# Weight matrices laid out by the host in one run per partition

## What was changed

The host reorders `w_ada`, `w_in`, `w_out`, `w_gate`, `w_up` and `w_down`, so that the 16 KB that one partition takes in one transfer are contiguous in memory, and the 128 partitions follow each other: a transfer is 2 MB in one piece. SBUF contents, the order of transfers and all waits are the same. The cached keys and values, the activations and the indirect transfers are not touched.

```diff
+    def tiles(w):
+        e, r, n = w.shape
+        return cc(w.reshape(e, r // 128, 128, n).transpose(0, 2, 1, 3)).reshape(e, 128, r // 128 * n)
+
+    def units(w):
+        return tiles(cc(w.reshape(w.shape[0], -1, 512).transpose(1, 0, 2)))
...
-        "w_ada": a["w_ada"][0], "w_in": a["w_in"][0], "w_out": a["w_out"][0], "w_pool": a["w_pool"][0],
+        "w_ada": units(a["w_ada"][0]), "w_in": units(a["w_in"][0]), "w_out": units(a["w_out"][0]), "w_pool": a["w_pool"][0],
...
-        "w_gate": a["w_gate"][0], "w_up": a["w_up"][0], "w_down": a["w_down"][0],
+        "w_gate": tiles(a["w_gate"][0]), "w_up": tiles(a["w_up"][0]), "w_down": tiles(a["w_down"][0]),
...
-                    sp.dma_start(slot[u], w_ada[:, :, ds((4 * it + u) * 512, 512)]).then_inc(w_full[u], 16)
+                    sp.dma_start(ring[:, u * U:(u + 1) * U], w_ada[ds(4 * it + u, 1), :, :].rearrange("a p n -> (a p) n")).then_inc(w_full[u], 16)
...
-                        sp.dma_start(w2, w_in[:, :, unit * 512:(unit + 1) * 512]).then_inc(s["w2_full"], 16)
+                        sp.dma_start(wbuf[:, :], w_in[unit]).then_inc(s["w2_full"], 16)
...
-                    sp.dma_start(eslot[p][i].rearrange("q (k n) -> q k n", k=k),
-                                 w[ds(e, 1), :, :, :].rearrange("a q k n -> (a q) k n")).then_inc(e_full[p][i], 16)
+                    sp.dma_start(eslot[p][i], w[ds(e, 1), :, :].rearrange("a q n -> (a q) n")).then_inc(e_full[p][i], 16)
```

More of the change, by code:

```diff
@@ L254, in _ @@
             sp.dma_start(xS[:, :, :], xT[:, :, NP:NT]).then_inc(s["x_in"], 16)
-            w_ada = d["w_ada"].rearrange("(k p) n -> p k n", p=128)
+            w_ada = d["w_ada"]
             with sp.Fori(0, 3) as it:
@@ L260, in _ @@
                     sp.wait_ge(s["ada_part"], 4 * it + u + 1)
-                    sp.dma_start(slot[u], w_ada[:, :, ds((4 * it + u) * 512, 512)]).then_inc(w_full[u], 16)
-            w_in = d["w_in"].rearrange("(k p) n -> p k n", p=128)
+                    sp.dma_start(ring[:, u * U:(u + 1) * U], w_ada[ds(4 * it + u, 1), :, :].rearrange("a p n -> (a p) n")).then_inc(w_full[u], 16)
+            w_in = d["w_in"]
             for u in range(4):
                 sp.wait_ge(s["ada_part"], 4 + 9 + u)
-                sp.dma_start(slot[u], w_in[:, :, u * 512:(u + 1) * 512]).then_inc(w_full[u], 16)
+                sp.dma_start(ring[:, u * U:(u + 1) * U], w_in[u]).then_inc(w_full[u], 16)
             sp.wait_ge(s["small"], 80)
@@ L303, in _ @@
                 batch_loads(b, None)
-            w_out = d["w_out"].rearrange("(k p) n -> p k n", p=128)
+            w_out = d["w_out"]
             sp.wait_ge(s["k_used"], 4 + NB * NCH)
             for u in range(2):
-                sp.dma_start(slot[u], w_out[:, :, u * 512:(u + 1) * 512]).then_inc(s[f"wo_full{u}"], 16)
+                sp.dma_start(ring[:, u * U:(u + 1) * U], w_out[u]).then_inc(s[f"wo_full{u}"], 16)
             sp.wait_ge(s["mixP"], 1 + 4)
@@ L315, in _ @@
             sp.dma_start(brt, d["b_route"]).then_inc(s["x_back"], 16)
-            wg = d["w_gate"].rearrange("e (k p) n -> e p k n", p=128)
-            wu = d["w_up"].rearrange("e (k p) n -> e p k n", p=128)
-            wd = d["w_down"].rearrange("e (k p) n -> e p k n", p=128)
+            wg, wu, wd = d["w_gate"], d["w_up"], d["w_down"]
             def load_expert(e, p, blk=None):
-                for i, (w, k) in enumerate(((wg, KT), (wu, KT), (wd, FF // 128))):
+                for i, w in enumerate((wg, wu, wd)):
                     if blk is not None:
                         sp.wait_ge(s[("gate_done", "gate_up", "down")[i]], blk + 1)
-                    sp.dma_start(eslot[p][i].rearrange("q (k n) -> q k n", k=k),
-                                 w[ds(e, 1), :, :, :].rearrange("a q k n -> (a q) k n")).then_inc(e_full[p][i], 16)
+                    sp.dma_start(eslot[p][i], w[ds(e, 1), :, :].rearrange("a q n -> (a q) n")).then_inc(e_full[p][i], 16)
             sp.wait_ge(s["v_used"], 8 + NB * NCH)
```

## What the kernel has to compute

```python
mod = (jax.nn.silu(c) @ w_ada + b_ada)[:, None, :]          # w_ada 1024 x 6144
h = _rmsnorm(x, g_attn_norm) * (1 + sc1) + sh1
z = h @ w_in                                                # w_in 1024 x 2048
...
y_pool = _pool_mix(u_ext, pos0, w_pool, pool_scale)
y_attn = attend(q, k, v)          # sample: over 4096 cached rows per sequence
mix = jnp.concatenate([y_pool, y_attn], axis=-1) @ w_out    # w_out 1024 x 1024
x = x + gt1 * mix
h2 = _rmsnorm(x, g_ffn_norm) * (1 + sc2) + sh2
x = x + gt2 * _hier_moe(h2, ...)
# 32 experts, two for each token; per expert
# w_gate, w_up 1024 x 512 and w_down 512 x 1024:
(jax.nn.silu(xb @ w_gate[e]) * (xb @ w_up[e])) @ w_down[e]
```

## The kernel as it stood

| | |
|---|---|
| time, median of three runs | 1244.21 us |
| span of the profiled execution | 1238.5 us |
| TensorE busy | 973.8 us (79%) |
| VectorE / ScalarE / GpSimd busy | 312.2 / 324.4 / 104.6 us |
| DMA, all queues | 418.65 MB in 210556 packets, mean 338 GB/s |
| SyncE's DMA queue (q1) | 395.05 MB in 193394 packets, 87.1% of 16 engines |
| chain that ended last | SyncE's queue 42%, PE 33%, DMA 14%, DVE 5% |
| of it, SyncE issuing expert weights (L326) | 36% |
| issue to landing, w_gate / w_up / w_down | 20.7 / 23.8 / 20.9 us (median) |

### Its profile

The page is one execution under the profiler, slowest core; times in us unless marked ns, Lnnn a source line. Parts: engine busy times, 40 slices in busy tenths (PEclk is TensorE's granted clock), DMA queues, the critical chain, the costliest instruction groups (busy, mean ns, idle before and its releaser), DMA issues.

```text
span 1238.5 us, 19550 instructions
## 1 busy us (share of the span) xinstructions
PE 973.8 (79%) x6934; PEld 489.3 (40%) x6934; DVE 312.2 (25%) x704; ACT 324.4 (26%) x971; POOL 104.6 (8%) x171
## 2 busy tenths in 40 slices
PE   5867976999986887889974987877777787787782
PEld 2322342535342352444443544434444343444442
DVE  1023312463715636540254000000000000000005
ACT  3021241637355555550141111011101111101101
POOL 0000000300000000000001111111111111111110
PEclk9677988999997987979976998889888989888995
DMA  9999999679879999998052999999999999999987
GB/s 341 387 387 318 369 273 335 245 270 367 312 267 374 349 383 349 326 387 311 1 203 103 366 397 396 396 394 395 397 397 397 393 395 397 396 396 394 395 330 237
DMA packets 210556, 418.65 MB, mean 338 GB/s; under 512 B 26513, under 2 KB 31250, under 8 KB 210514
## 3 DMA queue, kind: packets, MB, share of 16 engines
q1 hardware_dynamic: 193394, 395.05, 87.1%
q0 software_dynamic: 5424, 17.57, 3.7%
q10 hardware_dynamic: 11696, 5.50, 1.8%
HBM read 402.33 MB, written 15.74 MB: 338 GB/s over the span
## 4 chain that ended last, share of the span: by engine, by line
SPq 42%; PE 33%; DMA 14%; DVE 5%; issue 3%; ACT 3%; ACTq 0%; DVEq 0%; POOLq 0%; POOL 0%
SPq L326 36%; PE bank L1251 5%; PE bank L1298 4%; PE bank L1180 4%; DMA ring<-in_w_ada 3%; SPq L281 3%; PE bank L1172 3%; PE bank L1200 2%; PE bank L1254 2%; PE bank L1378 2%; DMA out_poolT<-uxr 2%; DMA ring<-in_w_up 2%; DMA ring<-in_kT 2%; DMA ring<-in_w_in 2%; PE bank L1129 1%
## 5 line engine op out<-in xcount | busy, mean ns | idle before, releaser
L1378 PE MATMUL bank<-ring,big 128*64 128x256 f32 x2048 | 280.3, 436 | 77.2 <-DMA ring<-in_w_gate 38.8
L1378 PEld LDWEIGHTS bank<-ring,big 128*64 128x64 f32 x2048 | 171.4, 157 | 198.4 <-issue 66.7
L1399 PE MATMUL bank<-ring,big 128*64 128x512 f32 x512 | 116.9, 599 | 15.5 <-ACT big L735 15.5
L733 ACT ACTIVATE big<-bank 128x256 f32<-128x256 f32 x32 | 12.3, 384 | 436.8 <-PE bank L1378 436.8
L1172 PE MATMUL bank<-ring,part 128*32 128x512 f32 x512 | 78.0, 700 | 31.7 <-ACT big L583 20.5
L1057 DVE TENSOR_TENSOR big<-big,bank 128x256 f32<-128x256 f32 x32 | 13.5, 421 | 352.7 <-ACT big L733 352.7
L1251 PE MATMUL bank<-hP,wbuf 128*128 128x512 f32 x192 | 87.6, 610 | 0.0
L583 ACT ACTIVATE big<-bank 128x256 f32<-128x256 f32 x128 | 47.8, 379 | 144.9 <-DVE big L817 135.5
L1180 PE MATMUL bank<-ring,big 128*16 128x128 f32 x2048 | 72.6, 285 | 0.3
L601 ACT ACTIVATE big<-big,ebias 128x256 f32<-128x256 f32 x128 | 63.5, 500 | 18.0 <-DVE ebias L842 18.0
L1399 PEld LDWEIGHTS bank<-ring,big 128*64 128x64 f32 x512 | 34.4, 137 | 77.5 <-issue 54.4
(11 more groups left out here) (265 smaller groups left out, 905.4 us busy)
## 6 DMA issues: line engine op xcount, KB each, us to landing
ring<-in_kT SPq DMA_DIRECT2D x256, 256.0 KB, 5.8
ring<-in_v SPq DMA_DIRECT2D x256, 256.0 KB, 6.1
ring<-in_w_gate SPq DMA_DIRECT2D x32, 2048.0 KB, 20.7
ring<-in_w_up SPq DMA_DIRECT2D x32, 2048.0 KB, 23.8
ring<-in_w_down SPq DMA_DIRECT2D x32, 2048.0 KB, 20.9
ring<-in_w_ada SPq DMA_DIRECT2D x12, 2048.0 KB, 17.8
ring<-in_w_in SPq DMA_DIRECT2D x4, 2048.0 KB, 19.1
wbuf<-in_w_in SPq DMA_DIRECT2D x4, 2048.0 KB, 11.8
```

The source lines that it names most:

```text
L1378: last = pe.matmul(B[1 + w][64 * f:64 * f + 64, 0:256], xv[:, c, h, :], wv[:, k, 256 * f:256 * f + 256], start=k == 0, stop=k == KT - 1)
L1399: last = pe.matmul(B[4 + p][64 * h:64 * h + 64, :], av[:, c, f, :], wv[:, k, 512 * h:512 * h + 512], start=k == 0, stop=k == FF // 128 - 1)
```

## On the chip

Change in run time: -3.9%.

The changed kernel takes 1194.29 us (median of four runs, 1192.19 to 1197.11) beside 1243.47 us for the kernel before, a ratio of 0.9605 with a 95% interval of 0.9587 to 0.9622. That is 49 us less (47 to 51 by the interval).

The account below looks back on a forecast made before the run. The prediction took DMA engines, paying a fixed cost per packet, to bound the first stage and the experts. From 1244 us it took 38 (experts), 6 (first stage) and 1 (middle stage): 1199 us, between 1185 and 1224.

Parts of the forecast that it names:

- That the first stage and the experts are bound by DMA, and that their two rates show a cost per packet: First stage and experts: DMA shares 1.05 and 1.04; 385 and 396 GB/s imply 10 ns per packet plus 36.4 per 1000 bytes.
- The experts' 41 us, less 3 for the gathers: Experts' stage: 30 experts gain 1.36 us each, 41 us; 3 off for gathers and result writes sharing engines with 606 ns packets.
- That TensorE would not take over the limit: Experts' stage: TensorE's 365 us of work still fit into the 423 us that remain.
- The first stage's 9 us, counted as 6: First stage: 16 transfers gain 0.56 us each, 9 us; 6 counted because the start waits for other inputs.
- The middle stage, 0 to 2 us: Middle stage: TensorE busy 374 of 450 us and mostly unchanged pages loaded, so nothing to 2 us gained.
- The way to the other side, engines that walk their own 128 KB and disturb each other, 1259 us: Experts' stage: engines disturb each other in memory or delay gathers; 396 falls to 385 GB/s, about 15 us added; slower 0.06.

## Afterwards

### Why the prediction was right

The main cause is the number of packets. Each packet costs a DMA engine 9.5 ns besides 36.6 ns per 1000 bytes, the two stages that are full of weight loads (`w_ada` and `w_in` at the start, the experts later) keep all 16 engines busy, and the change cuts a transfer of 2 MB from 1024 packets (512 for `w_down`) to 128. With the new order in memory but 2 KB and 4 KB packets as before, the kernel took 1241.36 us, as much as the kernel before (1241.66); with 16 KB packets whose partitions lie 528 KB apart for the experts it took 1191.56, as fast as the change; with 4 KB packets throughout it took 1217.21, where the price per packet said 1218.

The forecast was 1199 us (1185 to 1224), faster with a chance of 0.88. Measured: 1194.29.

- **That the first stage and the experts are bound by DMA, and that their two rates show a cost per packet.** Right. The forecast read it from 385 GB/s with 2 KB rows and 396 where a third of the weights had 4 KB rows. Its price of 10 ns per packet and 36.4 ns per 1000 bytes came out as 9.5 and 36.6 with the changed kernel's trace, and a run with 4 KB packets fell on that line (152.5 ns measured and calculated). The records of single packets show it without a line: 9 ns for a packet of 4 bytes, 84 for one of 2 KB, 611 for one of 16 KB at the shortest. The rate with 16 KB was put at some 430 GB/s for the weights; the stage shows 427 with the row gathers in it. The line's slope alone would be 16 / 36.6 ns x 1000 bytes = 437 GB/s. The Trainium skill, DMA: Bandwidth & Descriptors, section "Where 436 GB/s comes from", states a ceiling of 435 GB/s for the ports between the DMA engines and SBUF; this trace agrees with it, at 427. The same section has memory bind such loads at about 358 GB/s, half of what a stack gives its two cores; with one core at work the trace shows 427.
- **The experts' 41 us, less 3 for the gathers.** The sum came out, 37.8 us measured with the experts, but partly by luck, since the deduction's reason did not hold. The result writes did land later (8.3 us median, 6.3 before), but nothing waited for it that shows: TensorE waits for gathered rows once, ahead of the first block, 5.7 us before and 5.6 after, and for none of the later ones in either trace. What made the gain less than 41 is the price itself: with 9.5 ns per packet and 36.6 ns per 1000 bytes an expert gains 2 x 0.53 + 0.23 = 1.29 us, and 30 of them 39 us. The stretch of the timelines around 890 us shows 17.24 us from one expert to the next before and 15.94 after, 1.30 less; over the 30 experts the mean is 17.2 and 16.0.
- **That TensorE would not take over the limit.** Right, and with more room than forecast. The groups of the experts' products in 650 to 1200 us, before and then after (line, engine, operation, tiles, count; busy us, mean ns of one; idle us ahead and what ended it):

```profile
L1378 PE MATMUL bank<-ring,big 128*64 128x256 f32 x2034 | 278.7, 437 | 77.2 <-DMA ring<-in_w_gate 38.8 <-DMA ring<-in_w_up 37.6 <-ACT big L729 0.8
...
L1364 PE MATMUL bank<-cst,big 128*128 128x128 f32 x128 | 21.5, 292 | 5.7 <-DMA big<-h2d,gix 5.7
```

```profile
L1375 PE MATMUL bank<-ring,big 128*64 128x256 f32 x2048 | 236.7, 385 | 83.3 <-DMA ring<-in_w_up 49.1 <-DMA ring<-in_w_gate 33.5 <-ACT big L726 0.8
...
L1361 PE MATMUL bank<-cst,big 128*128 128x128 f32 x132 | 22.1, 291 | 5.6 <-DMA big<-h2d,gix 5.6
```

  The products still wait for weights: 76.4 us before and 82.6 after, w_gate and w_up together. The second line of each is the turning of the gathered rows, with its wait for them.
- **The first stage's 9 us, counted as 6.** This term was sized too small: the stage's end moved by 7.7 us. The caution, that the start waits for other inputs, was worth little more than 1 us.
- **The middle stage, 0 to 2 us.** Right: 0.5 us. In this stage, the walk over the cached pages, the w_in loads have the new layout too, but TensorE is busy for 374 of the 450 us and the key and value pages kept their layout.
- **The way to the other side, engines that walk their own 128 KB and disturb each other, 1259 us.** It did not come about: neither with the partitions side by side (427 GB/s) nor 528 KB apart (427 GB/s).

A reader of the old profile could have taken another cause for the main one: SyncE's queue was 42% of the chain, held up to 10.4 us by one issue. Giving a third of the experts' issues to ScalarE's queue, with the old layout, left the kernel at 1243.18 us (ratio 1.0012, 0.9997 to 1.0027) and the stage at 396 GB/s. The queue was full because the engines behind it were slow.

### What to carry to other kernels

Where a stage keeps all DMA engines full, put its rate beside its mean packet size: here the weights came at 385 GB/s in packets of 2 KB, and in the experts' stage at 410 in packets of 4 KB and 427 in packets of 16 KB, each packet costing 9.5 ns besides its bytes. Lay out weights on the host so that what one partition takes in one transfer is one run; whether the partitions lie side by side or 528 KB apart did not matter, and runs of 4 KB already gave 24 of the 49 us. An issuing queue that leads the chain may only be waiting for room, so look at the DMA share first: at 1.04 there was nothing to issue faster.

### What the runs showed of the hardware

A packet of 2 KB pays 9.5 ns on 75 ns of bytes, one eighth more. The Trainium skill, DMA: Bandwidth & Descriptors, section "Why small descriptors are slow (HBM only)", gives two fixed costs: about 3 cycles of an engine's bus for each packet, where one cycle moves 32 bytes, and 32 bytes of descriptor metadata. By the 36.6 ns per 1000 bytes of these traces that would be an estimated 3.5 and 1.2 ns. The measured cost is about twice their sum.

TensorE's clock rose with the DMA rate. In 710 to 1140 us the granted clock was 1.00 after the change (2.4 GHz throughout), 0.91 before (partly at 1.2 GHz), and 0.96 with 4 KB packets. Before, TensorE stood for 2.3 to 2.4 us ahead of the second product of a block (w_up), and that product took 5.36 us, the first one (w_gate) 3.67; after, it stood for 1.8 to 1.9 us, and the second product took 3.67 too. The busy time of these products fell from 278.7 to 236.7 us (437 to 385 ns each), nearly as much as the kernel gained, but it was not the cause: they wait for weights either way, 76.4 and 82.6 us. The run with the old layout and two issuing queues shows it too: there the products took 417 ns each, 254.2 us in all, waited 99.2 us for weights, and the kernel was no faster (1243.18 us). That the shorter stands brought the higher clock is what the runs suggest; no run held the loads fixed and changed the clock alone.
